# Gate, up and router weights with eight neighbouring rows per partition, and x stored with its columns in that order

### Which function is being tuned?

```
x1  = layer_norm(alpha * x + mix, ln1_g, ln1_b)          # alpha = 2 ** 0.25
scores = sigmoid(x1 @ w_router)                          # 64 experts, the best 8 per token
ffn = sum over the chosen e of
        weight[e] * (silu(x1 @ w_gate[e]) * (x1 @ w_up[e])) @ w_down[e]
    + (silu(x1 @ w_sh_gate) * (x1 @ w_sh_up)) @ w_sh_down
y   = layer_norm(alpha * x1 + ffn, ln2_g, ln2_b)
# w_gate[e], w_up[e]: 1024 x 256; w_down[e]: 256 x 1024; w_router: 1024 x 64; float32
```

### Which lines change?

Row p\*8 + k of a gate, up or router matrix now goes to partition p, piece k, so each partition reads eight neighbouring rows: one run of 8 KB for gate or up (2 KB for the router) in place of eight runs of 1 KB (256 bytes). To match, the mixing stage writes column p\*8 + k of x1 to place k\*128 + p, so that piece k of x1 holds the columns p\*8 + k. Where x1 serves as the residual, VectorE reads it back in the natural order through a strided view. The down weights, the outputs and all matmuls keep their forms.

```diff
+        by_row = lambda t: t.rearrange("t (p k) -> t p k", k=KT)
...
-            for dst, src in ((wr[:], g.w_router[0].rearrange("(k p) n -> p k n", p=P)),
+            for dst, src in ((wr[:], g.w_router[0].rearrange("(p k) n -> p k n", k=KT)),
...
-                    nc.gpsimd.tensor_tensor(x1[u][:], res[u][:], ln_b[:], ALU.add).then_inc(x1_ready, 1)
+                    nc.gpsimd.tensor_tensor(x1[u][:].rearrange("t (k p) -> t p k", k=KT), by_row(res[u][:]),
+                                            by_row(ln_b[:]), ALU.add).then_inc(x1_ready, 1)
...
+        by_row = lambda t: t.rearrange("t (p k) -> t p k", k=KT)
+        own_by_row = x_own[:].rearrange("t (k p) -> t p k", k=KT)
...
                     sp.dma_start(raw_gu[u][:, at * WD:(at + 1) * WD].rearrange("p (k f) -> p k f", f=F),
-                                 w.rearrange("(k p) f -> p k f", p=P)).then_inc(gu_in[u], 16)
+                                 w.rearrange("(p k) f -> p k f", k=KT)).then_inc(gu_in[u], 16)
...
                         nc.vector.scalar_tensor_tensor(
-                            out=y[half][:], in0=x_own[:, half * 512:(half + 1) * 512], scalar=ALPHA, in1=y_ps[half][:],
-                            op0=ALU.mult, op1=ALU.add).then_inc(kept, 1)
+                            out=by_row(y[half][:]), in0=own_by_row[:, half * P // 2:(half + 1) * P // 2, :],
+                            scalar=ALPHA, in1=by_row(y_ps[half][:]), op0=ALU.mult, op1=ALU.add).then_inc(kept, 1)
...
-                    nc.vector.scalar_tensor_tensor(out=sums[t % 8][0:n, :], in0=x_own[0:n, :], scalar=ALPHA,
-                                                   in1=sums[t % 8][0:n, :], op0=ALU.mult, op1=ALU.add).then_inc(tail_added, 1)
+                    nc.vector.scalar_tensor_tensor(out=by_row(sums[t % 8][0:n, :]), in0=own_by_row[0:n, :, :], scalar=ALPHA,
+                                                   in1=by_row(sums[t % 8][0:n, :]), op0=ALU.mult, op1=ALU.add
+                                                   ).then_inc(tail_added, 1)
```

### Where does the old version spend its time?

The page is one execution under the profiler, slowest core; times in us unless marked ns, Lnnn a source line. Parts: engine busy times, 40 slices in busy tenths (PEclk is TensorE's granted clock), DMA queues, the critical chain, the costliest instruction groups (busy, mean ns, idle before and its releaser), DMA issues. The chain is left out here.

```text
span 4206.8 us, 67735 instructions
## 1 busy us (share of the span) xinstructions
PE 3690.5 (88%) x21000; PEld 2518.2 (60%) x21001; DVE 2153.5 (51%) x4082; ACT 1617.4 (38%) x3323; POOL 1345.6 (32%) x1087
## 2 busy tenths in 40 slices
PE   7999995888879988969965879999999999999991
PEld 4444443666646656647853556667676666667660
DVE  1700995777755545536873235544444443443446
ACT  1011111666644434436631134433333433333433
POOL 0112210000033333323324744444444444444444
PEclk9999997999989989989977989999999999999996
DMA  3003335333089999983315469987888977787886
GB/s 112 20 24 146 138 97 125 71 80 68 2 322 408 409 381 374 401 351 107 106 53 176 137 207 253 275 238 196 218 225 227 268 170 192 190 209 176 230 203 192
DMA packets 362907, 818.10 MB, mean 194 GB/s; under 512 B 32665, under 2 KB 212121, under 8 KB 327383
## 3 DMA queue, kind: packets, MB, share of 16 engines
q0 software_dynamic: 121760, 487.71, 38.3%
q1 hardware_dynamic: 240958, 327.91, 24.8%
HBM read 659.79 MB, written 156.10 MB: 194 GB/s over the span
## 5 line engine op out<-in xcount | busy, mean ns | idle before, releaser
L1750 POOL DMA_INDIRECT y_s<-y_rows,scatter_now x322 | 546.4, 1697 | 414.2 <-DVE scatter_now L1938 231.4
L1815 PE MATMUL y_ps<-down_w,hiddenT 128*128 (+1 forms) x1416 | 639.9, 595 | 1.3 <-DVE y_rows L1939 1.3
L1824 PE MATMUL gate_up_ps<-gu_high,x_highT 128*128 128x512 f32 x1416 | 573.7, 405 | 31.6 <-DVE x_lowT L1914 21.5
L198 PE MATMUL p_bank<-xT,wcol 128*128 128x512 f32 (+1 forms) x1600 | 595.5, 532 | 2.6 <-ACT rows L300 1.1
L1826 PE MATMUL gate_up_ps<-gu_high,x_lowT 128*128 128x512 f32 x1416 | 557.5, 394 | 0.0
L1825 PE MATMUL gate_up_ps<-gu_low,x_highT 128*128 128x512 f32 x1416 | 555.8, 392 | 0.0
L198 PEld LDWEIGHTS p_bank<-xT,wcol 128*128 128x128 f32 x1600 | 280.1, 192 | 301.0 <-issue 298.1
L1815 PEld LDWEIGHTS y_ps<-down_w,hiddenT 128*128 128x128 f32 x1416 | 256.0, 191 | 257.8 <-issue 257.5
L1742 POOL DMA_INDIRECT x_rows<-x_s,gather_now x179 | 179.7, 1004 | 583.5 <-DVE gather_now L1908 525.0
L1920 DVE TENSOR_TENSOR gu_low<-gu_raw,gu_high 128x1024 fp32r<-128x1024 f32 x260 | 301.1, 1221 | 110.7 <-ACT gu_high L1863 105.4
L1948 DVE TENSOR_TENSOR hidden<-silu_gate,gate_up_ps 128x256 f32<-128x256 f32 x177 | 74.3, 420 | 515.3 <-ACT silu_gate L1881 515.3
(11 more groups left out here) (280 smaller groups left out, 5737.0 us busy)
## 6 DMA issues: line engine op xcount, KB each, us to landing
gu_raw<-in_w_gate_dram SPq DMA_DIRECT2D x64, 1024.0 KB, 11.7
gu_raw<-in_w_up_dram SPq DMA_DIRECT2D x64, 1024.0 KB, 15.4
down_w<-in_w_down_dram SPq DMA_DIRECT2D x64, 1024.0 KB, 6.7
wcol<-in_w_in_dram SPq DMA_DIRECT2D x20, 512.0 KB, 4.0
x_s<-x SPq DMA_DIRECT2D x17, 512.0 KB, 3.0
x_own_rows<-x_s SPq DMA_DIRECT2D x17, 512.0 KB, 3.9
out_dram<-rows POOLq DMA_DIRECT2D x8, 1024.0 KB, 7.7
x_res<-in_x_prompt_dram SPq DMA_DIRECT2D x16, 512.0 KB, 4.9
```

The lines of the kernel that those rows point to most:

```text
L198: mm = nc.tensor.matmul(bank[c][:, 0:n], wcol[u][:, k, :], xT[:, k, s:s + n], start=(k == 0), stop=(k == KT - 1))
L1750: pool.indirect_dma_start(out=g.y[half], out_offset=bass.IndirectOffsetOnAxis(ap=to[half][:], axis=0), in_=y[half][:], in_offset=None, com ...
L1815: mm = nc.tensor.matmul(y_ps[half][:], hT[:, k, :], down[:, w(half, k)], start=(k == 0), stop=(k == F // P - 1))
L1824: nc.tensor.matmul(out, x_high[:, k, :], both(gu_high, k), start=(k == 0), stop=False)
```

### How fast was the old version?

| | |
|---|---|
| time, median of 3 executions (lowest to highest) | 4208.65 us (4205.72 to 4213.99) |
| span of the profiled execution | 4206.8 us |
| TensorE (PE) busy | 3690.5 us, 88% |
| VectorE (DVE) busy | 2153.5 us, 51% |
| ScalarE (ACT) busy | 1617.4 us, 38% |
| GpSimd (POOL) busy | 1345.6 us, 32% |
| DMA packets | 362907, of them 212121 under 2 KB, 818.10 MB |
| GpSimd's addition that writes x1 (L1303), 17 tiles | 2347 to 2416 ns, median 2402 ns |
| GpSimd idle before c_norm (L1294), until VectorE was done | 131.0 us in 16 waits |
| load of the shared expert's gate and up weights, in the chain of waits from 2225.84 us | 8.82 us |
| GpSimd's indirect stores of slot_pair (L1761) in the shared blocks | 136 of 975 ns |
| TensorE's other waits, 2480 to 4130 us | 6.3, 2.3 and 1.3 us |

### What was predicted before the run?

The prediction took TensorE to set the end, with 29 us of waits in the blocks. Its terms, 3 + 4 + 2 + 2 - 2.4 = 8.6 us saved, gave about 4200 us; it predicted 4201 us, range 4189 to 4212.

### What happened to the run time?

Slower: a run takes 2.5% more time than it did.

The changed kernel takes 4315.17 us (median of 4 executions, 4306.48 to 4329.23) against 4208.15 us before: a ratio of 1.0253, 95% interval 1.0232 to 1.0274. It is 107 us slower, where 7 us faster was forecast.

A forecast was written before the change was run, and what follows sets the result against it.

The forecast's parts named there:

- TensorE sets the end and waits only 29 us, so a lighter weight traffic can win only a share of that: From 2480 us to the end of the blocks, TensorE's waits of 29 us were taken to limit the possible gain.
- Longer pieces lighten the traffic, 2 us less for gathered rows: In the blocks from 2480 us, TensorE's 9.7 us of waits for gathered rows were to shrink by 2 us.
- 3 us less for the first load of the stage: At the stage's start, the shared weights' 8.82 us on the chain, with nothing to hide them, were to shrink by 3 us.
- 4 us less for the wait named "issue", read as the split weights: In the blocks from 2480 us, TensorE's 9.2 us of "issue" waits, read as the split weights, were to shrink by 4 us.
- 2 us back from the clock: TensorE's granted clock, a little lower where the DMA share was 0.96, was to give 2 us.
- GpSimd's strided store may take twice as long, 2.4 us on the last tile: Mixing stage: GpSimd's addition, about 2.40 us a tile, if doubled, would be absorbed except on the last tile, costing 2.4 us.
- VectorE's strided reads cost nothing: VectorE's strided reads of the own rows fall where GpSimd's 136 indirect stores set the pace, so they add no time.
- The strongest way to the other side: Routed blocks: 8 KB packets delay scatters, TensorE waits for output buffers; 24 us less 8.6, about 4224 us; slower given 0.09.

### Why was the prediction wrong?

The main cause: the change makes the weights' DMA packets 8 KB long where they were 1 KB, and the gathers and scatters that feed and empty every block share the same DMA engines with those packets, about one for one. With the new order, the strided store and the strided reads all kept and only the pieces cut, the time rises with the piece, most of it between 2 and 4 KB:

```
piece                                ratio to before (95% interval)   TensorE waits for gathered rows
1 KB, two transfers a matrix         0.9976 (0.9963 to 0.9989)        5.4 us
2 KB, two transfers                  1.0026 (1.0015 to 1.0037)        19.6 us
4 KB, two transfers                  1.0195 (1.0177 to 1.0213)        59.0 us
8 KB, two (even, odd partitions)     1.0208 (1.0191 to 1.0225)        49.9 us
8 KB, one transfer (the change)      1.0253 (1.0232 to 1.0274)        57.8 us
```

Under a load, a gather's 128 packets share the engines with about as many of the weights', so from its first packet to its last it takes 3.91 us with 8 KB packets of 332 ns, and 1.90 us with 1 KB packets of 51 ns. From issue to last packet the gathers that met a load took 7.7 us, not 6.4, and the scatters 9.3 us, not 7.6 (medians). The two scatters of a block took 5.21 us from the first packet to the last, 4.70 before, and at the 90th percentile 7.63, 5.24 before.

How that becomes 98 us of the profiled span (the changed kernel's profiled execution is the fastest of its four, so it shows 98 of the 107 us), by TensorE's own account: all of it lies in the routed blocks, since the stage starts at the same time (2225 us) and the shared blocks end at the same time (2477 us). From 2480 us to their end TensorE's idle time rises from 36.9 to 102.4 us (+65.5; gathered rows give 48 of it, from 9.7 to 57.8), and its busy time for the same matmuls from 1611.1 to 1643.6 us (+32.5). The second part goes with the clock: after a wait of 3.68 us the granted clock was 0.78 over the next 5 us, and eight projections took 4.51 us, not 3.60. The projections and transposes, which come right after the wait, account for 17 and 6 us of the rise. By the trace's clock records TensorE ran at 1.2 GHz, half its clock, during 24.7 us of these blocks before and 70.4 us after, and was busy in 17.6 and 60.4 us of that. Half of the 42.8 us more, 21 us, is therefore an estimate of what the clock added at most; where the other 11 us of busy time come from stays open.

The step that failed: the sum had no term for what long weights' packets do to the small transfers that share their engines, and took 2 us off TensorE's wait for gathered rows; that wait rose by 48 us.

Point by point:

- **TensorE sets the end and waits only 29 us, so a lighter weight traffic can win only a share of that.** Right as a bound on the gain. The other side was left out: the 29 us were read as if the transfers behind them had slack. A scatter landed 5.9 us after the start of its issue (median), two scatters and a gather pass one after another through GpSimd, and a block lasts about 10 us; the ring of scatter, refill and gather was nearly as long as a block. The signs were in the profile before: ScalarE's 166.7 us of waiting for scatters, and VectorE's 144.7 us in 84 waits, about every second block.
- **Longer pieces lighten the traffic, 2 us less for gathered rows.** The first half is true for the weights themselves (the up matrix landed in 12.2 us, not 15.4; ScalarE's wait for it fell from 23.8 to 4.0 us; the DMA share from 0.84 to 0.77 over the routed blocks), and it won no time that the end shows. The second half is wrong in sign: TensorE's wait for gathered rows rose from 9.7 to 57.8 us.
- **3 us less for the first load of the stage.** It went from 8.82 to 6.94 us, 1.9 us less, and nothing of it was left when the shared blocks ended, at 2477 us in both kernels.
- **4 us less for the wait named "issue", read as the split weights.** It rose from 9.2 to 12.0 us although the weights landed earlier; no run shows what it was a wait for.
- **2 us back from the clock.** It went the other way; from 2600 to 2800 us, where loads are densest, the granted clock fell from 0.98 to 0.95.
- **GpSimd's strided store may take twice as long, 2.4 us on the last tile.** It took 2425 ns a tile, not 2402. The doubt was idle: the expert stage began within a microsecond of where it had.
- **VectorE's strided reads cost nothing.** They did grow, from 688 to 1048 ns each in the shared blocks, and cost nothing: these blocks ended at 2477 us in both kernels.
- **The strongest way to the other side: 8 KB packets hold up the scatters, TensorE waits for free output buffers, 0.15 us in each of 161 routed blocks, 4224 us.** The cause is the one that happened, the path is not: TensorE's wait for output buffers stayed at 1.3 us, and the time was lost in waits for gathered rows, which come late when the scatters before them or they themselves are held up. It was given a chance of 0.09 and 0.15 us a block; the 98 us are 0.61 us a block. The size was guessed, not worked out: the 2.0 us by which a gather wholly under a load grew, once in each of the 61 expert loads of this stretch, gives some 120 us as an upper estimate, in hindsight.

With 1 KB pieces in the new order the kernel took 4199 us, 0.24% less than the one before and close to the 4201 us forecast. That is luck and bears out no term of the sum: its gains were all to come from the long pieces, which that kernel does not have. Where these 8 to 10 us come from was not tried.

Was it the earlier landing of the weights, which moves ScalarE's and VectorE's splitting in the block? No. With 1 KB pieces and three quarters of each up matrix left out, a load lasted 7.9 us against 8.2 in the changed kernel, and the time was 4182 us. And with 4 KB pieces a load took as long as with 1 KB (10.6 and 10.7 us), and the time was 86 us longer.

Why is 8 KB hardly worse than 4 KB? With 8 KB the load is over sooner (8.2 to 8.5 us), so fewer transfers meet one: 62 to 64 gathers in place of 76, 147 to 153 scatters in place of 184. Those that do took about as long for gathers (7.4 to 7.7 us against 7.7) and somewhat longer for scatters (9.1 to 9.3 against 8.8). The counts fit the two effects working against each other; no run changed one of them alone.

What stays open: the share of the gathers against that of the scatters, and why a gather that meets a load starts 4.4 us after its issue, not 1.7, even behind 1 KB packets. The down weights, in 4 KB pieces in every kernel, were not tried in shorter ones.

### What carries over to other kernels?

When small transfers that the critical ring waits for share the DMA engines with bulk loads that nobody waits for, the bulk loads' packet length is a price paid by the small ones: here about one bulk packet for each of theirs. Work it out from the packet times before making a bulk load "more efficient", and look for the ring's slack against a block's period, not for the DMA share, which fell here as the kernel got slower. If a bulk load is early enough already, leave its pieces short: here pieces of 1 KB cost nothing, 2 KB some 0.5% more than 1 KB, 4 KB some 2%.

### What was not expected of the hardware?

- 8 KB packets in transfers of 64 neighbouring partitions took 482 ns on average against 332 to 335 ns for transfers of all partitions or of every other one, and the kernel took 4496 us, not 4299. The Trainium skill, "SBUF — State Buffer", section "Door 1: The DMA port swizzle", states that partitions 0 to 63 reach only half of the memory's DMA ports; the run agrees in direction, though no run shows that the ports are the cause. "Can I just issue two DMAs to hit both halves?" in the Trainium skill, on the same page, warns against the very split.
- About one weights' packet for each gather packet held at 1 KB (170 for 128) as at 8 KB (122 for 128), so the weights' share of an engine's time during a gather rose from 29% (170 x 51 of 170 x 51 + 128 x 169 ns) to 65% with nothing but the length of their packets.
- A gather that met a load of 1 KB packets took 6.4 us from issue to last packet, one that met none 4.1 us. The difference came before its first packet (4.4 us after the issue, not 1.7); from first to last packet it was even quicker, 2.0 us against 2.4.
- A packet of 8 KB took 332 ns where eight of 1 KB took 8 x 51 = 408 ns: the long form does save 19% of the engines' time for the weights.
